# A decoder layer on one core: keys of one token block chosen first, its expert rows fetched two tiles sooner, fewer row products in two later stages

## The chip, the cores and the metric

The kernel runs on one core of one Trainium2 chip. The metric is the time of one execution in microseconds (us), as the device reports it. Engines are called PE (matrix products), DVE (vector), ACT (activation), POOL (GpSimd) and SP (the engine that issues most DMAs).

## What is computed

One layer of a post-norm decoder over 512 tokens of 1024 features, in float32: a mixer, a cross-attention, and then a retrieval of experts (PEER), which takes most of the time and has all of the change. Its core, cut:

```python
q = jnp.einsum('td,de->te', xt, w_query).reshape(n_tok, PEER_HEADS, 2, HALF_KEY)
sc = jnp.einsum('thpk,hpnk->thpn', q, sub_keys)          # 8 heads x 2 halves x 128 keys
va, ia = lax.top_k(sc[:, :, 0], 16)
vb, ib = lax.top_k(sc[:, :, 1], 16)
cand = (va[..., :, None] + vb[..., None, :]).reshape(n_tok, 8, 256)
top, flat = lax.top_k(cand, 16)
expert = ia[flat // 16] * 128 + ib[flat % 16]             # 128 experts for each token
gate = jax.nn.softmax(top, axis=-1)
act = gelu(jnp.einsum('tkd,td->tk', w_down[expert], x))
out = jnp.einsum('tk,tkd->td', gate * act, w_up[expert])
x = layernorm(alpha * x + out)
```

## The kernel before

The 512 tokens are four blocks of 128. Blocks 0 to 2 are computed densely: PE multiplies them with all 16,384 rows of `w_down` in 128 tiles (the down stage), and later with all of `w_up` in 128 tiles (the up stage), and a matrix of gates picks the right products. Block 3, `GB`, is the gathered block: for each of its tokens 128 rows of `w_down`, and later of `w_up`, are fetched by an indirect DMA that POOL issues, and DVE does one dot product for each (`dot`, "a dot" below). The last 16 tokens of block 2 also go by gathered rows.

**The score stage** comes ahead of the down stage. It has 16 units (8 heads, 2 halves). For each unit PE makes the scores, and DVE copies them out of PSUM (L1247) and finds the 16 best keys of each of the four blocks in `top_subkeys` (L991 to L1001), then copies values and places to `v16` and `i16` (L1253, L1255). DVE does it in a loop of four rounds of four units.

**A tile of the down stage.** For tile `u`, counted from 0, SP loads 512 KB into `raw` (a ring of `W4 = 4`), ACT copies the high part to `w_hi` (L1575), POOL subtracts to get the low part `w_lo` (`split_low`, L1536), and PE runs 24 matmuls (L1312 to L1314). ACT then applies gelu (L1581) into `act_t`, which SP stores to `act_d`. In its program for tile `u`, POOL first splits tile `u + 3`, and then issues the gathers that are due. PE's wait for its tile is `pe.wait_ge(split_done, u + 1)`; SP's load of tile `u + 8` waits for the split of tile `u + 4`.

**Choice and rounds.** From tile `LEAD = 11` on, each dense block has `BLOCK_TILES = 33` tiles: 17 for the choice of its experts, 16 for rounds in which its gate matrix is built. The choice is `top_experts` on DVE, which calls `between()` ten times, each time for one dot, so that the rows keep flowing. After it DVE makes the gates and `picks`, and PE turns the picks (`turn_picks`, L1682) ahead of tile `LEAD + 33 b + 15`: tiles 26, 59 and 92. DVE chooses for the gathered block first, ahead of block 0. PE waits for the picks in program order, so a late choice holds up tile 26, 59 or 92. While block 1 or 2 is in its choice stage, the gate matrix of the block before it is stored to `gate_d`, 8 MB in 16 pieces, from ACT's queue.

**When rows are asked for.** `dot_steps` gives each of the dots a tile number, `asked` turns it into the tile in which POOL asks for the row that takes the freed buffer, four rows on (`ROWS = 4` buffers):

```python
gathers = [asked(dots[m - ROWS]) if m >= ROWS else LEAD + m // 2 for m in range(NR)]
...
if r >= ROWS:
    pool.wait_ge(row_free, r - ROWS + 1)
```

So POOL's gather of row `r` waits until dot `r - 4` is done, and what stands behind it in POOL's program, the next split among it, waits too. Rows are counted from 0, and dot `r` is the one that uses row `r`.

Of the kernel before, what the change touches and what calls it, by code (L numbers as in the profile page):

```python
# [4 lines left out]

F32 = mybir.dt.float32
F32R = mybir.dt.float32r
# [13 lines left out]
TB = S // P  # L21
# [960 lines left out]
    return last  # L982


def top_subkeys(nc, k, step, done, s, scores):

    best, place, rest = k["best"], k["place"], k["rest"]
    for b in range(TB):  # L990
        step(nc.vector.max(best[:, s, b, 0:8], scores[:, b, :]))  # L991
    done()
    for b in range(TB):
        step(nc.vector.max_index(place[:, s, b, 0:8], best[:, s, b, 0:8], scores[:, b, :]))
        step(nc.vector.match_replace(rest[:, b, :], best[:, s, b, 0:8], scores[:, b, :], NEG))
    done()
    for b in range(TB):
        step(nc.vector.max(best[:, s, b, 8:16], rest[:, b, :]))
    done()
    for b in range(TB):  # L1000
        step(nc.vector.max_index(place[:, s, b, 8:16], best[:, s, b, 8:16], rest[:, b, :]))  # L1001


# [102 lines left out]
def score_parts(nc, ctx, t, units, ring, next_ring, room):  # L1106
# [18 lines left out]
    x2_split = t["x2_split"]  # L1125
    passed_pool, passed_dve = sem("passed_pool2"), sem("passed_dve2")
    dve_step = sem("dve2_step")
    rounds = NS // RING

    def scores_sp(sp):  # L1130
# [102 lines left out]
            next_ring.high_first(act, s)  # L1233

    def scores_dve(dve):
        steps = Count(dve_step)

        def done():
            dve.wait_ge(dve_step, steps.n)

        with dve.Fori(0, rounds) as r:

            dve.sem_clear(dve_step)
            steps.n = 0
            for s in range(RING):
                dve.wait_ge(ss_done, RING * r + (s + 1))
                nc.vector.tensor_copy(sc[:, s], ps[:, 4 + s, :].rearrange("p (b n) -> p b n", b=TB)  # L1247
                                      ).then_inc(sc_ready, 1)
                held(dve, sc_ready, RING * r + (s + 1), passed_dve)
                top_subkeys(nc, k, steps.up, done, s, sc[:, s])  # L1250
                done()
                unit = bass.ds(RING * r + s, 1)
                steps.up(nc.vector.tensor_copy(t["v16"][:, :, unit, :].rearrange("p b o n -> p b (o n)"),  # L1253
                                               k["best"][:, s]))
                steps.up(nc.vector.tensor_copy(t["i16"][:, :, unit, :].rearrange("p b o n -> p b (o n)"),  # L1255
                                               k["place"][:, s]))
            done()

    return sc_ready, scores_sp, scores_pool, scores_pe, scores_act, scores_dve


DB = TB - 1
# [9 lines left out]
ACTS = 4  # L1272
ROWS = 4
LEAD = 11
BLOCK_TILES = 33
CHOICE_TILES = 17
EXP_TILE = 6
# [37 lines left out]
    return last  # L1315


CHOICE_DOTS = 10
BLOCK_DOTS = tuple(range(1, 18)) + (17,) + tuple(i for i in range(18, 33) for _ in range(1 + (i % 2 or i == 32)))
X_FIRST = 2 * len(BLOCK_DOTS) + 22  # L1320


def dot_steps():

    steps = []
    for b in range(DB):
        steps += [LEAD + BLOCK_TILES * b + i for i in BLOCK_DOTS]
    first = LEAD + BLOCK_TILES * DB
    left = NR - len(steps)
    return steps + [first + i * (TILES - first) // left for i in range(left)]  # L1330
# [12 lines left out]
def program(nc, t, all_units, out, rings):  # L1343
# [6 lines left out]
    with ctx:  # L1350
# [62 lines left out]
        def h_slot(of, s):  # L1413
# [23 lines left out]
        act_step = sem("act4_step")  # L1437
        var_ready, sd_ready, res_ready, out_done = sem("var4_ready"), sem("sd4_ready"), sem("res_ready"), sem("out_done")
        dve_step = sem("dve3_step")
        sc_ready, scores_sp, scores_pool, scores_pe, scores_act, scores_dve = score_parts(  # L1440
            nc, ctx, t, units, query_ring, ring, flat_g[:, 0:8192])
        block = ctx.enter_context(nc.Block())

# [2 lines left out]

        def asked(step):

            in_rounds = step < tail and (step - LEAD) % BLOCK_TILES >= CHOICE_TILES
            return max(LEAD, step + (2 if in_rounds else 1))  # L1450

        gathers = [asked(dots[m - ROWS]) if m >= ROWS else LEAD + m // 2 for m in range(NR)]
        last_round = ROUNDS * DB - XROUNDS
        halves = 2 * ROUNDS

# [73 lines left out]
        @block.gpsimd  # L1529
        def _(pool):  # L1530
            front_pool(pool)
            scores_pool(pool)
            def split_low(u):
                s = u % W4
                pool.wait_ge(hi_done, u + 1)
                nc.gpsimd.tensor_tensor(w_lo[:, s, :], raw[:, s, :], w_hi[:, s, :].bitcast(F32),  # L1536
                                        ALU.subtract).then_inc(split_done, 1)

            def gather(r):

# [12 lines left out]
            for u in range(TILES):  # L1553
                if 0 < u < SPLIT_TILE:
                    split_low(u + W4 - 1)
                if u == LEAD:
                    pool.wait_ge(experts_ready, 1)
                for r in range(NR):
                    if min(gathers[r], TILES - 1) == u:
                        gather(r)  # L1560
            for j in range(TILES):
                if j == 0:
                    for m in range(ROWS - 1):
                        gather(NR + m)
                if j + ROWS - 1 < HK:
                    gather(NR + ROWS - 1 + j)
# [198 lines left out]
        def _(dve):  # L1765
# [118 lines left out]
            step(nc.vector.tensor_copy(numbers[:], k["iota"][:].unsqueeze(2).broadcast_to([P, P, RJ])))  # L1884
            done()
            dve.wait_ge(xb_ready, 1)
            for b in range(DB):
                first = made[0]
                top_experts(nc, step, done, k, b, lambda: dots_until(made[0] + 1),
                            lambda: dve.wait_ge(half_done, halves * b) if b else None,  # L1890
                            lambda: dve.wait_ge(half_free, halves * b) if b else None, picks)
                dve.wait_ge(exp_out, b + 2)

                gates(nc, step, done, k, gparts[:, 0], GSCALE)
                done()
                step(nc.vector.tensor_copy(picks[:, 2], gparts[:, 0]))
                done()
                nc.vector.tensor_tensor(picks[:, 3], gparts[:, 0], picks[:, 2], ALU.subtract).then_inc(picks_ready, 1)
                if b == KEPT:
                    step(nc.vector.scalar_tensor_tensor(out=gparts[:, 1], in0=picks[:, 0], scalar=float(NK),  # L1900
                                                        in1=picks[:, 1], op0=ALU.mult, op1=ALU.add))
                    done()
                    nc.vector.tensor_copy(k["flat"][:], gparts[:, 1]).then_inc(x_picked, 1)
                dots_until(first + CHOICE_DOTS + 2)
                dve.wait_ge(picks_turned, b + 1)
                for i in range(ROUNDS - XROUNDS if b == KEPT else ROUNDS):
                    rho = ROUNDS * b + i
                    q = rho % 2
                    if rho >= 2:
                        dve.wait_ge(half_done, 2 * rho - 2)  # L1910
                    tok = slice(RT * i, RT * i + RT)
                    of = [cols[:, j, tok].rearrange("p (g j) -> p g j", j=RJ).unsqueeze(2).broadcast_to(
                        [P, RT // RJ, P, RJ]) for j in range(4)]
                    many = numbers[:].unsqueeze(1).broadcast_to([P, RT // RJ, P, RJ])
                    nc.vector.tensor_tensor(eq_b[:], many, of[1], ALU.is_equal).then_inc(eq_step, 1)
                    nc.vector.tensor_tensor(eq_a[:, q], many, of[0], ALU.is_equal).then_inc(eq_step, 1)
                    dve.wait_ge(eq_step, 2 * rho + 1)
                    nc.vector.tensor_tensor(gb[:, q, 0], eq_b[:], of[2], ALU.mult).then_inc(gb_step, 1)
                    nc.vector.tensor_tensor(gb[:, q, 1], eq_b[:], of[3], ALU.mult).then_inc(gb_step, 1)
                    dve.wait_ge(eq_step, 2 * rho + 2)  # L1920
                    dve.wait_ge(gb_step, 2 * rho + 2)
                    dve.sem_inc(gb_ready, 1)
                    dots_until(made[0] + (4 if i == 1 else 1 + i % 2))
                dots_until(first + len(BLOCK_DOTS))

            for u in range(tail, TILES):
                dots_until(sum(t0 <= u for t0 in dots))
# [186 lines left out]
```

## Time and profile before

| | us |
|---|---|
| median of 3 runs (1536.8 to 1539.18) | 1538.27 |
| the profiled execution, its own time | 1539.28 |
| its span, first to last instruction | 1537.5 |
| PE busy, share of the span | 1519.9, 99% |
| DVE busy | 1157.1, 75% |
| POOL busy | 755.0, 49% |
| ACT busy | 638.9, 42% |

The span is the time from the first to the last instruction. An engine's busy time is the union of its instructions. The down stage begins at about 437 us of the span and ends at about 1010 us; the choice stage of block 0 is tiles 11 to 27, that of block 1 tiles 44 to 60, that of block 2 tiles 77 to 93.

### The profile page before, as it was taken

Reading aid. Unit: us, or ns where it says so; the run is one execution under the profiler, and the core shown is the slowest. Engines: PE = TensorE matmul, PEld = TensorE weight load, DVE = VectorE, ACT = ScalarE, POOL = GpSimd, SP = SyncE. Lnnn points to the kernel's source line nnn. Section 1 sums busy time; section 2 is a strip of 40 time slices with the busy share of each in tenths; the row PEclk is TensorE's granted clock in tenths of the full one; section 3 lists DMA queues with packets and bytes.
Section 4 is the critical chain, followed back from the end, with each engine's and each line's share of the span. In section 5 each row is a group of like instructions: output and inputs, shape, how many; then the busy total and the mean of one; then the engine's idle time right before and its main releaser. Section 6 shows DMA issues by size and latency. Waiting matters only on the chain.

```text
span 1537.5 us, 23600 instructions
## 1 busy us (share of the span) xinstructions
PE 1519.9 (99%) x8616; PEld 1368.8 (89%) x8616; DVE 1157.1 (75%) x2403; ACT 638.9 (42%) x855; POOL 755.0 (49%) x469
## 2 busy tenths in 40 slices
PE   9999999999999999999999999999999999999996
PEld 8888899889899999999999999988888888888885
DVE  5563262477999978787877785888888888888886
ACT  4323244422234456445644673443333333333333
POOL 1553472224355887878786878632222323222230
PEclk9999999999999999999999999999999999999998
DMA  7622250333246999999899999989999999999981
GB/s 287 228 96 83 98 176 29 110 125 106 84 139 192 338 325 308 347 416 363 307 353 416 355 325 343 378 336 332 358 352 338 352 335 347 354 341 353 373 329 55
DMA packets 146253, 418.24 MB, mean 272 GB/s; under 512 B 18000, under 2 KB 52064, under 8 KB 145888
## 3 DMA queue, kind: packets, MB, share of 16 engines
q1 hardware_dynamic: 100648, 252.84, 47.4%
q0 software_dynamic: 39168, 142.62, 24.9%
q10 hardware_dynamic: 6328, 21.33, 3.5%
q8 instruction: 68, 1.11, 0.3%
q14 instruction: 41, 0.34, 0.1%
HBM read 371.36 MB, written 45.37 MB: 271 GB/s over the span
## 4 chain that ended last, share of the span: by engine, by line
PE 89%; DMA 6%; POOL 2%; DVE 1%; ACT 0%; issue 0%; SPq 0%; ACTq 0%; DVEq 0%
PE ps L1745 11%; PE ps L1744 11%; PE ps L1743 11%; PE ps L1312 8%; PE ps L1313 8%; PE ps L1314 8%; PE ps L429 6%; PE ps L431 6%; PE ps L430 6%; DMA raw<-in_down_t 2%; DMA act_d<-act_t 2%; POOL w_lo L1536 2%; PE ps L1167 1%; PE ps L1168 1%; PE ps L1169 1%; PE ps L1696 1%
## 5 line engine op out<-in xcount | busy, mean ns | idle before, releaser
L1575 ACT ACTIVATE w_hi<-raw 128x1024 fp32r<-128x1024 f32 x252 | 266.5, 1058 | 353.2 <-PE ps L1745 304.0
L1312 PE MATMUL ps<-b_hi,w_hi 128*128 128x368 f32 x1024 | 341.2, 333 | 3.5 <-ACT act_t L1581 3.5
L1313 PE MATMUL ps<-b_lo,w_hi 128*128 128x368 f32 x1024 | 336.6, 329 | 0.0
L1314 PE MATMUL ps<-b_hi,w_lo 128*128 128x368 f32 x1024 | 336.4, 329 | 0.0
L1536 POOL TENSOR_TENSOR w_lo<-raw,w_hi 128x1024 fp32r<-128x1024 f32 x119 | 286.8, 2412 | 72.9 <-ACT w_hi L1575 71.6
L1549 POOL DMA_INDIRECT rows<-in_w_up,expert x128 | 151.4, 1183 | 342.5 <-DVE ps L1864 330.7
L1744 PE MATMUL ps<-w_lo,b_hi 128*128 128x512 f32 x768 | 298.8, 389 | 0.0
L1745 PE MATMUL ps<-w_hi,b_lo 128*128 128x512 f32 x768 | 298.8, 389 | 0.0
L1743 PE MATMUL ps<-w_hi,b_hi 128*128 128x512 f32 x768 | 298.8, 389 | 0.0
L1785 DVE SCALAR_TENSOR_TENSOR rows<-rows,ps 128x1024 f32<-128x1024 f32 x144 | 174.1, 1219 | 80.9 <-DMA rows<-in_w_down,expert 67.5
L1871 DVE TENSOR_TENSOR w_lo<-raw,w_hi 128x1024 fp32r<-128x1024 f32 x133 | 162.9, 1225 | 71.3 <-ACT w_hi L1575 71.3
L1312 PEld LDWEIGHTS ps<-b_hi,w_hi 128*128 128x128 f32 x1024 | 192.1, 188 | 4.4 <-issue 4.3
L1313 PEld LDWEIGHTS ps<-b_lo,w_hi 128*128 128x128 f32 x1024 | 192.3, 188 | 0.0
L1314 PEld LDWEIGHTS ps<-b_hi,w_lo 128*128 128x128 f32 x1024 | 192.1, 188 | 0.0
L1744 PEld LDWEIGHTS ps<-w_lo,b_hi 128*128 128x128 f32 x768 | 144.2, 188 | 30.0
L1745 PEld LDWEIGHTS ps<-w_hi,b_lo 128*128 128x128 f32 x768 | 144.2, 188 | 29.8
L1743 PEld LDWEIGHTS ps<-w_hi,b_hi 128*128 128x128 f32 x768 | 144.2, 188 | 29.8
L1864 DVE SCALAR_TENSOR_TENSOR ps<-rows,gparts,ps 128x1024 f32<-128x1024 f32 x128 | 164.3, 1284 | 0.8
L230 POOL TENSOR_TENSOR w_lo<-raw,w_hi 128x1024 fp32r<-128x1024 f32 x40 | 99.8, 2499 | 115.4 <-ACT w_hi L269 115.2
L1581 ACT ACTIVATE act_t<-ps 128x368 f32<-128x368 f32 x128 | 61.1, 477 | 227.4 <-PE ps L1314 213.6
L1549 POOL DMA_INDIRECT rows<-in_w_down,expert x128 | 124.5, 973 | 44.4 <-DVE rows L1785 18.5
L1592 ACT ACTIVATE gmat<-ps 128x512 f32<-128x512 f32 x96 | 99.0, 1143 | 0.0
(287 smaller groups left out, 2508.2 us busy)
## 6 DMA issues: line engine op xcount, KB each, us to landing
raw<-in_down_t SPq DMA_DIRECT2D x128, 512.0 KB, 5.5
raw<-in_up_t SPq DMA_DIRECT2D x128, 512.0 KB, 5.6
raw<-in_units SPq DMA_DIRECT2D x75, 512.0 KB, 3.3
act_d<-act_t SPq DMA_DIRECT2D x124, 192.0 KB, 6.2
c<-act_d SPq DMA_DIRECT2D x124, 192.0 KB, 5.7
gate_d<-gmat ACTq DMA_DIRECT2D x32, 512.0 KB, 8.3
v<-gate_d SPq DMA_DIRECT2D x16, 512.0 KB, 7.2
i<-gate_d SPq DMA_DIRECT2D x16, 512.0 KB, 7.0
```

The lines of the kernel that those rows point to most:

```text
L1312: nc.tensor.matmul(out, ring.w_hi[:, s, w], b_hi[:, c, 0:T], start=c == 0, stop=False)
L1313: nc.tensor.matmul(out, ring.w_hi[:, s, w], b_lo[:, c, 0:T], start=False, stop=False)
L1314: last = nc.tensor.matmul(out, ring.w_lo[:, s, w], b_hi[:, c, 0:T], start=False, stop=c == KC - 1)
L1536: nc.gpsimd.tensor_tensor(w_lo[:, s, :], raw[:, s, :], w_hi[:, s, :].bitcast(F32), ALU.subtract).then_inc(split_done, 1)
L1549: nc.gpsimd.indirect_dma_start(rows[:, j, :], None, t["w_down"] if r < NR else t["w_up"], bass.IndirectOffsetOnAxis(ap=ids, axis=0)).then_ ...
L1575: nc.scalar.activation(w_hi[:, u % W4, :], raw[:, u % W4, :], ACT.Copy).then_inc(hi_done, 1)
L1743: nc.tensor.matmul(o, hh[:, b, :], w_hi[:, s, c], start=j == 0, stop=False)
L1744: nc.tensor.matmul(o, hh[:, b, :], w_lo[:, s, c], start=False, stop=False)
L1745: last = nc.tensor.matmul(o, hl[:, b, :], w_hi[:, s, c], start=False, stop=j == TILES - 1)
L1785: nc.vector.scalar_tensor_tensor(out=row, in0=row, scalar=1.0, in1=xb, op0=ALU.mult, op1=ALU.mult, accum_out=into).then_inc(row_free, 1)
L1864: nc.vector.scalar_tensor_tensor(out=acc, in0=rows[:, r % ROWS, :].rearrange("p (i c) -> p i c", i=2), scalar=coef[:, j:j + 1], in1=acc, o ...
L1871: nc.vector.tensor_tensor(w_lo[:, s, :], raw[:, s, :], w_hi[:, s, :].bitcast(F32), ALU.subtract).then_inc(split_done, 1)
```

## The change

It does three things.

**In the score stage**, the loop of DVE runs three rounds instead of four. In the last four units (12 to 15) DVE chooses only the keys of block 3, then goes on to the gathered block's `top_experts`. The keys of blocks 0 to 2 of these units are made afterwards (`last_keys`), one unit at a time, with one dot behind each.

**The rows of the gathered block** are asked for from tile 9 (`ASK_FIRST`) instead of 11, and four dots (`EARLY_DOTS`) stand ahead of block 0's choice. From there on each row that POOL asks for in block 0's stage is four later in the row order than it was at the same tile.

**In the choice stages of blocks 1 and 2**, two of the ten calls of `between()` make no dot, and the two steps 6 and 12 ask for no row. The number of dots over all is the same.

```diff
-def top_subkeys(nc, k, step, done, s, scores):
+def top_subkeys(nc, k, step, done, s, scores, blocks=range(TB)):
...
-    for b in range(TB):
+    for b in blocks:
...
-        with dve.Fori(0, rounds) as r:
+        with dve.Fori(0, rounds - 1) as r:
...
+        dve.sem_clear(dve_step)
+        steps.n = 0
+        for s in range(RING):
+            u = RING * (rounds - 1) + s
+            dve.wait_ge(ss_done, u + 1)
+            nc.vector.tensor_copy(sc[:, s], ps[:, 4 + s, :].rearrange("p (b n) -> p b n", b=TB)).then_inc(sc_ready, 1)
+            dve.wait_ge(sc_ready, u + 1)
+            last_keys(dve, s, GB, TB)
+
+    def last_keys(dve, s, b0, b1):
+
+        def done():
+            dve.wait_ge(dve_step, steps.n)
+
+        u = RING * (rounds - 1) + s
+        top_subkeys(nc, k, steps.up, done, s, sc[:, s], range(b0, b1))
+        done()
+        steps.up(nc.vector.tensor_copy(t["v16"][:, b0:b1, u, :], k["best"][:, s, b0:b1]))
+        steps.up(nc.vector.tensor_copy(t["i16"][:, b0:b1, u, :], k["place"][:, s, b0:b1]))
+        done()
...
+ASK_FIRST = 9
+EARLY_DOTS = (10, 11, 12, 13)
...
-CHOICE_DOTS = 10
-BLOCK_DOTS = tuple(range(1, 18)) + (17,) + tuple(i for i in range(18, 33) for _ in range(1 + (i % 2 or i == 32)))
+CHOICE_CALLS = 10
+PASSED_CALLS = ((), (3, 7), (3, 7))
+FIRST_DOTS = tuple(range(1, 18)) + (17,) + tuple(i for i in range(18, 33) for _ in range(1 + (i % 2 or i == 32)))
+BLOCK_DOTS = (FIRST_DOTS,) + 2 * (tuple(i for i in FIRST_DOTS if i not in (6, 12)),)
...
-    steps = []
+    steps = list(EARLY_DOTS)
     for b in range(DB):
-        steps += [LEAD + BLOCK_TILES * b + i for i in BLOCK_DOTS]
+        steps += [LEAD + BLOCK_TILES * b + i for i in BLOCK_DOTS[b]]
...
-            in_rounds = step < tail and (step - LEAD) % BLOCK_TILES >= CHOICE_TILES
-            return max(LEAD, step + (2 if in_rounds else 1))
-
-        gathers = [asked(dots[m - ROWS]) if m >= ROWS else LEAD + m // 2 for m in range(NR)]
+            in_rounds = LEAD <= step < tail and (step - LEAD) % BLOCK_TILES >= CHOICE_TILES
+            return step + (2 if in_rounds else 1)
+
+        gathers = [asked(dots[m - ROWS]) if m >= ROWS else ASK_FIRST + m // 2 for m in range(NR)]
...
-                if u == LEAD:
+                if u == ASK_FIRST:
                     pool.wait_ge(experts_ready, 1)
...
             dve.wait_ge(xb_ready, 1)
+            for s in range(RING):
+                last_keys(dve, s, 0, GB)
+                dots_until(s + 1)
             for b in range(DB):
                 first = made[0]
-                top_experts(nc, step, done, k, b, lambda: dots_until(made[0] + 1),
+                calls = count()
+                top_experts(nc, step, done, k, b,
+                            lambda: dots_until(made[0] + (next(calls) not in PASSED_CALLS[b])),
```

**DVE, end of the score stage.** This is the difference behind the last instruction of the loop: before, DVE went from the loop straight to the gathered block's candidates (L1025); now four units of one block each stand between, of which the first is shown. L1263 is the copy of the scores out of PSUM, L1275 and L1276 the copies to `v16` and `i16`.

```order
+L1263 COPY gmat<-ps 128x512
+L991 MAX gmat<-gmat 128x8
+L994 MAX_INDEX gmat<-gmat 128x8
+L995 MATCH_REPLACE gmat<-gmat 128x128
+L998 MAX gmat<-gmat 128x8
+L1001 MAX_INDEX gmat<-gmat 128x8
+L1275 COPY v<-gmat 128x16
+L1276 CAST i<-gmat 128x16
```

Moved is the work of the other three blocks. It stands now behind `numbers` (L1908, the last instruction ahead of block 0's choice), four times; this is the first of them, with the first of the early dots (L1809) at its end:

```order
L1908 CAST numbers<-iota 128x256
L991 MAX gmat<-gmat 128x8 x3
L994 MAX_INDEX gmat<-gmat 128x8
L995 MATCH_REPLACE gmat<-gmat 128x128
L994 MAX_INDEX gmat<-gmat 128x8
L995 MATCH_REPLACE gmat<-gmat 128x128
L994 MAX_INDEX gmat<-gmat 128x8
L995 MATCH_REPLACE gmat<-gmat 128x128
L998 MAX gmat<-gmat 128x8 x3
L1001 MAX_INDEX gmat<-gmat 128x8 x3
L1275 COPY v<-gmat 128x3x16
L1809 SCALAR_TENSOR_TENSOR rows,dn<-rows,ps 128x1024
```

**POOL, from the start of the down stage.** `w_lo` is the split of a tile, `rows` a gather. Before, POOL's program from tile 1 on (the first eleven splits are those of tiles 4 to 14):

```order
L1536 TENSOR_TENSOR w_lo<-raw,w_hi 128x1024 [waits down_hi_done] x11
L1549 DMA rows<-in_w_down,expert 128x1024 [waits experts_ready]
L1549 DMA rows<-in_w_down,expert 128x1024
L1536 TENSOR_TENSOR w_lo<-raw,w_hi 128x1024 [waits down_hi_done]
L1549 DMA rows<-in_w_down,expert 128x1024 x2
L1536 TENSOR_TENSOR w_lo<-raw,w_hi 128x1024 [waits down_hi_done]
L1549 DMA rows<-in_w_down,expert 128x1024 [waits row3_free]
L1536 TENSOR_TENSOR w_lo<-raw,w_hi 128x1024 [waits down_hi_done]
L1549 DMA rows<-in_w_down,expert 128x1024 [waits row3_free]
L1536 TENSOR_TENSOR w_lo<-raw,w_hi 128x1024 [waits down_hi_done]
L1549 DMA rows<-in_w_down,expert 128x1024 [waits row3_free]
```

And now (its first nine splits are those of tiles 4 to 12):

```order
L1560 TENSOR_TENSOR w_lo<-raw,w_hi 128x1024 [waits down_hi_done] x9
L1573 DMA rows<-in_w_down,expert 128x1024 [waits experts_ready]
L1573 DMA rows<-in_w_down,expert 128x1024
L1560 TENSOR_TENSOR w_lo<-raw,w_hi 128x1024 [waits down_hi_done]
L1573 DMA rows<-in_w_down,expert 128x1024 x2
L1560 TENSOR_TENSOR w_lo<-raw,w_hi 128x1024 [waits down_hi_done]
L1573 DMA rows<-in_w_down,expert 128x1024 [waits row3_free]
L1560 TENSOR_TENSOR w_lo<-raw,w_hi 128x1024 [waits down_hi_done]
L1573 DMA rows<-in_w_down,expert 128x1024 [waits row3_free]
L1560 TENSOR_TENSOR w_lo<-raw,w_hi 128x1024 [waits down_hi_done]
L1573 DMA rows<-in_w_down,expert 128x1024 [waits row3_free] x2
L1560 TENSOR_TENSOR w_lo<-raw,w_hi 128x1024 [waits down_hi_done]
```

The gathers start behind the split of tile 12 instead of 14. Behind the split of tile 16 there are now two gathers, of rows 6 and 8 in this order, and behind that of tile 17 two more, of rows 7 and 9. So the split of tile 17 stands behind the gather of row 8, which waits for dot 4, the first dot inside block 0's choice; before, it stood behind the gather of row 4, which waits for dot 0, at the same place inside that choice.

## Rows read from the trace of the kernel before

**Rows 1.** The page: the span

```profile
span 1537.5 us, 23600 instructions
```

**Rows 2.** Waits, whole span: engine, line, releaser; us in total, times, longest

```profile
PE ps L1312 <- ACT act_t L1581: 3.5, 3, 1.6
...
PE ps L1711 <- DVEq L1828: 0.8, 1, 0.8
...
DVE eq_b L1915 <- PE ps L1682: 13.1, 2, 6.6
```

**Rows 3.** Timeline of PE: start us, us, instruction, idle ahead of it and releaser

```profile
505.03 0.33 PE L1312 MATMUL ps<-b_hi,w_hi 128*128 128x368 f32 x1
...
541.03 0.40 PE L1682 MATMUL ps<-ident_h,picks 128*128 128x128 f16 x4
...
685.86 0.41 PE L1312 MATMUL ps<-b_hi,w_hi 128*128 128x368 f32 x1 [0.56 <-ACT act_t L1581]
...
699.65 0.41 PE L1312 MATMUL ps<-b_hi,w_hi 128*128 128x368 f32 x1 [1.26 <-ACT act_t L1581]
...
837.44 0.41 PE L1312 MATMUL ps<-b_hi,w_hi 128*128 128x368 f32 x1 [1.64 <-ACT act_t L1581]
```

**Rows 4.** Timeline of ACT in block 1's choice stage

```profile
683.13 1.06 ACT L1575 ACTIVATE w_hi<-raw 128x1024 fp32r<-128x1024 f32 x1 [3.15 <-DMA raw<-in_down_t]
```

**Rows 5.** Windows: us, busy us of PE, PEld, DVE, ACT, POOL, clock, DMA share, GB/s

```profile
650.00:702.00 52.00, 50.18 (x302) 49.49 (x301) 43.15 (x78) 19.81 (x26) 37.25 (x23) 1.00 1.03 416
```

**Rows 6.** Timeline of DVE: first copy of the last round, and its last unit

```profile
433.98 0.69 DVE L1247 COPY gmat<-ps 128x512 f32<-128x512 f32 x1 [0.67 <-DVE i L1255]
...
453.20 0.68 DVE L1247 COPY gmat<-ps 128x512 f32<-128x512 f32 x1
454.03 0.87 DVE L991 MAX8 gmat<-gmat 128x8 f32<-128x128 f32 x4
454.94 0.09 DVE L994 MATCH_VALUE_LOAD gmat<-gmat 128x8 f32 x1
...
458.06 0.09 DVE L1001 MATCH_VALUE_LOAD gmat<-gmat 128x8 f32 x1
...
459.35 1.82 DVE L1253 COPY v<-gmat 128x64 f32 x1
...
461.48 0.29 DVE L1025 TENSOR_TENSOR c<-v 128x128 f32<-128x128 f32 x1 [0.21 <-DVE i L1255]
```

**Rows 7.** Timeline of POOL: three splits and three gathers

```profile
458.73 2.39 POOL L1536 TENSOR_TENSOR w_lo<-raw,w_hi 128x1024 fp32r<-128x1024 f32 x1 [1.60 <-ACT w_hi L1575]
...
475.09 2.40 POOL L1536 TENSOR_TENSOR w_lo<-raw,w_hi 128x1024 fp32r<-128x1024 f32 x1 [1.97 <-ACT w_hi L1575]
...
491.20 1.09 POOL L1549 DMA_INDIRECT rows<-in_w_down,expert  x1 [6.05 <-DVE expert L1881]
...
500.91 0.95 POOL L1549 DMA_INDIRECT rows<-in_w_down,expert  x1 [0.16 <-issue]
501.88 2.42 POOL L1536 TENSOR_TENSOR w_lo<-raw,w_hi 128x1024 fp32r<-128x1024 f32 x1
...
535.46 0.95 POOL L1549 DMA_INDIRECT rows<-in_w_down,expert  x1 [1.30 <-DVE rows L1785]
```

**Rows 8.** Timeline of DVE: expert numbers, block 0's choice and its picks

```profile
490.68 0.23 DVE L1881 CAST expert<-gparts 128x128 uint32<-128x128 f32 x1
...
491.91 0.95 DVE L1025 TENSOR_TENSOR c<-v 128x128 f32<-128x128 f32 x4
...
495.59 1.22 DVE L1785 SCALAR_TENSOR_TENSOR rows<-rows,ps 128x1024 f32<-128x1024 f32 x1 [1.59 <-DMA rows<-in_w_down,expert]
...
502.69 1.22 DVE L1785 SCALAR_TENSOR_TENSOR rows<-rows,ps 128x1024 f32<-128x1024 f32 x1 [1.61 <-DMA rows<-in_w_down,expert]
...
535.98 2.95 DVE L1896 CAST picks<-gparts 128x128 f16<-128x128 f32 x1
538.97 0.29 DVE L1898 TENSOR_TENSOR picks<-gparts,picks 128x128 f16<-128x128 f32 x1
```

More of the change, by code:

```diff
@@ L3 @@
 from contextlib import ExitStack
-from itertools import accumulate
+from itertools import accumulate, count
 F32 = mybir.dt.float32
@@ L982, in first_queries @@
     return last
-def top_subkeys(nc, k, step, done, s, scores):
+def top_subkeys(nc, k, step, done, s, scores, blocks=range(TB)):
     best, place, rest = k["best"], k["place"], k["rest"]
-    for b in range(TB):
+    for b in blocks:
         step(nc.vector.max(best[:, s, b, 0:8], scores[:, b, :]))
     done()
-    for b in range(TB):
+    for b in blocks:
         step(nc.vector.max_index(place[:, s, b, 0:8], best[:, s, b, 0:8], scores[:, b, :]))
@@ L996, in top_subkeys @@
     done()
-    for b in range(TB):
+    for b in blocks:
         step(nc.vector.max(best[:, s, b, 8:16], rest[:, b, :]))
     done()
-    for b in range(TB):
+    for b in blocks:
         step(nc.vector.max_index(place[:, s, b, 8:16], best[:, s, b, 8:16], rest[:, b, :]))
@@ L1127, in score_parts @@
     dve_step = sem("dve2_step")
+    steps = Count(dve_step)
     rounds = NS // RING
@@ L1235, in scores_dve @@
     def scores_dve(dve):
-        steps = Count(dve_step)
         def done():
             dve.wait_ge(dve_step, steps.n)
-        with dve.Fori(0, rounds) as r:
+        with dve.Fori(0, rounds - 1) as r:
             dve.sem_clear(dve_step)
@@ L1257, in scores_dve @@
             done()
-    return sc_ready, scores_sp, scores_pool, scores_pe, scores_act, scores_dve
+        dve.sem_clear(dve_step)
[15 more added lines that the diff above has]
+        done()
+    return sc_ready, scores_sp, scores_pool, scores_pe, scores_act, scores_dve, last_keys
 DB = TB - 1
@@ L1315, in down_tile @@
     return last
-CHOICE_DOTS = 10
-BLOCK_DOTS = tuple(range(1, 18)) + (17,) + tuple(i for i in range(18, 33) for _ in range(1 + (i % 2 or i == 32)))
-X_FIRST = 2 * len(BLOCK_DOTS) + 22
+CHOICE_CALLS = 10
+PASSED_CALLS = ((), (3, 7), (3, 7))
+FIRST_DOTS = tuple(range(1, 18)) + (17,) + tuple(i for i in range(18, 33) for _ in range(1 + (i % 2 or i == 32)))
+BLOCK_DOTS = (FIRST_DOTS,) + 2 * (tuple(i for i in FIRST_DOTS if i not in (6, 12)),)
+X_FIRST = len(EARLY_DOTS) + sum(len(x) for x in BLOCK_DOTS[0:2]) + 20
 def dot_steps():
-    steps = []
+    steps = list(EARLY_DOTS)
     for b in range(DB):
-        steps += [LEAD + BLOCK_TILES * b + i for i in BLOCK_DOTS]
+        steps += [LEAD + BLOCK_TILES * b + i for i in BLOCK_DOTS[b]]
     first = LEAD + BLOCK_TILES * DB
@@ L1439, in program @@
         dve_step = sem("dve3_step")
-        sc_ready, scores_sp, scores_pool, scores_pe, scores_act, scores_dve = score_parts(
+        sc_ready, scores_sp, scores_pool, scores_pe, scores_act, scores_dve, last_keys = score_parts(
             nc, ctx, t, units, query_ring, ring, flat_g[:, 0:8192])
@@ L1903, in _ @@
                     nc.vector.tensor_copy(k["flat"][:], gparts[:, 1]).then_inc(x_picked, 1)
-                dots_until(first + CHOICE_DOTS + 2)
+                dots_until(first + CHOICE_CALLS - len(PASSED_CALLS[b]) + 2)
                 dve.wait_ge(picks_turned, b + 1)
@@ L1923, in _ @@
                     dots_until(made[0] + (4 if i == 1 else 1 + i % 2))
-                dots_until(first + len(BLOCK_DOTS))
+                dots_until(first + len(BLOCK_DOTS[b]))
             for u in range(tail, TILES):
```

## The prediction

> **What bounds the kernel now.** I read the page first, then the waits, then the timelines at the places that these name. PE is busy all but 17 us of the span [rows 1], and the whole list of its waits in the down stage has two lines: 3.5 us in three pieces behind ACT's gelu, and 0.8 us behind DVE in an extra round at the end of the stage, which the change doesn't touch [rows 2]. The timeline places the three: 0.56 and 1.26 us in the choice stage of block 1, 1.64 us in that of block 2 [rows 3]. So PE's own work sets the end nearly everywhere. At most 3.46 us can be won by this change, 0.22% of the time, and whatever holds PE anew is lost in full.
>
> Why PE waited there: ACT had stood 3.15 us behind the load of `raw` ahead of the split of a tile's weights [rows 4], and gelu stands behind that on ACT. In this stretch the DMA engines are full, share 1.03 at 416 GB/s [rows 5]: the loads of the tiles, the gathered rows, the stores of the activations and the store of the gate matrix of the block before all meet.
>
> **What the removed rows give.** A row set is 128x1024 in float32, 0.524 MB; at 416 GB/s [rows 5] that is 1.26 us. Two fewer in each stage free 2.5 us, and one of them lies ahead of the first stall. The stalls are 1.82 us in block 1 and 1.64 us in block 2 [rows 3]. So all 3.46 us can go. Against it: the freed time is shared with the gate store, which may only finish sooner. Bounds: 1.0 us (the share of one stream of several) and 3.46. I take 3.4, since the stalls are shorter than the time that is freed. The two dots themselves (1.22 us each, as in [rows 8]) cost DVE nothing here and save nothing: DVE waits for PE's turning of the picks anyway, 13.1 us in two waits, 6.6 the longest [rows 2].
>
> **The score stage.** In the last round a unit of four blocks takes 0.83 us from the copy of the scores to the first MAX, then 0.87 us for the four MAX, 3.12 us for index, replace and the second MAX (454.94 to 458.06), 1.29 us for the last index with its gap, then the two small copies, 0.35 us [rows 6]. A block's share of the middle is 0.22 + 0.77 + 0.27 = 1.26 us. One block alone: 6.15 - 3 x 1.26 = 2.4 us up to the copy to `v`; since the tails of single instructions are no longer hidden by the next, 2.6, and with the copies 2.9 us. Three blocks alone: 5.32 - 1.26 + 0.35 = 4.4 us. So four units cost 4 x (2.9 + 4.4) = 29.2 us where they took 27.5 (433.98 to 461.48), of which 1.6 was the copy at 459.35 held behind POOL's split of 458.73 [rows 6, 7].
>
> DVE reaches the gathered block's candidates at about 433.5 (the loop's 0.67 us branch is gone) + 11.6 + 0.4 = 445.5, 16.0 us sooner than 461.48. The expert numbers follow at 490.9 - 16.0 = 474.9 [rows 8]. POOL comes to its first gather behind the split of tile 12, at 475.09 + 2.40 = 477.5 [rows 7]. Its wait of 6.05 us is gone. That alone is worth nothing: no wait of PE stands in that stretch.
>
> **The opening of block 0.** The gain of 16 us is not kept. Behind the gathered block's choice, at 491.9 - 16.0 = 475.9, come the three other blocks, 4 x 4.4 = 17.6 us, and the four early dots, 4 x 1.2 = 4.8 us. Block 0's choice, which began at 491.91 [rows 8], begins at 498.3 if nothing is held. What is held: the copy to `v` took 1.82 us instead of 0.2 when POOL's split was under way [rows 6, 7], and a conversion issued at 535.98, inside the gather of 535.46 to 536.41 [rows 7], took 2.95 us [rows 8], so it was held 2.5 us past that gather, which is the length of a split. In this stretch POOL is splitting or gathering for 2.4 to 4.3 us of each 4 us tile. There are four copies to `v` and the conversion of `numbers`: by laying them beside POOL's cadence I get 1.7 us for the conversion (475.9 against a split that ends at 477.5), 0.6 for the first copy, 0 or 2.7 for the second, and nothing for the last two, when POOL itself waits for a dot. That is 2.3 to 5.0 us; I take 4.7. So block 0's choice begins at 503.0, and its first dot, which is now dot 4, at 505.1 (the 3.68 us from 491.91 to 495.59 less the 1.59 of waiting [rows 8]) and ends at 506.3.
>
> **Who waits for it.** POOL's gather of row 8 waits for dot 4, and the split of tile 17 stands behind it. Gather 0.95 and split 2.42 [rows 7]: the split ends at 506.4 + 0.95 + 2.42 = 509.8. PE starts tile 17 at 505.03 [rows 3]. It had 0.7 us in hand before (split 501.88 to 504.30 [rows 7]); now it waits 4.8 us. Behind it rows 7 and 9 are asked for in one tile, so the next split comes 4.7 us later where a tile takes 4.0 (36 us for the nine tiles from 505.03 to 541.03 [rows 3]): 0.6 us more. After that POOL needs some 3.5 us a tile (500.91 to 504.30, one gather and one split [rows 7]) and catches up. A second account from the other side: from the start of block 0's first dot to the picks DVE took 43.7 us (495.59 to 539.26), 1.6 of it waiting [rows 8]; from 505.1 this gives 547.2, or 544.5 if the holds of copies inside are shorter, against a PE that wants them at 541.03 + 5.4 = 546.4. So the loss is 5.4 to 6.2 us by either wait, not the sum of both; I take 5.5. With nothing held it is 0.1 at tile 17, 0.8 at tile 18 and up to 1.5 at the picks. With both waits at their worst I put it at 8.
>
> Other parts cost nothing: the early dots find their rows landed (4.4 us from a gather at 491.20 to its dot [rows 7, 8]; the first is asked for at 477.5 and wanted at 482.6), and the gathers of rows 0 to 3 fall where POOL was idle. Every other dot keeps its place.
>
> **A rule beside it.** The Trainium skill, page "SBUF — State Buffer", section "Who interferes with whom", says that VectorE in a two-port mode, which its plain float32 copy between SBUF tensors can be, and GpSimd exclude each other for a whole instruction, and whichever issues first has the port. The copy of 459.35 agrees. By this rule a copy issued during a gather would be next in turn and wait for the rest of that gather alone, under 1 us; the 2.95 us row reads otherwise. Rival 2 is what the rule makes of the time.
>
> **Sum.** Profiled execution 1539.28 + 5.5 - 3.4 = 1541.4. It stands 1.0 above the median of the runs, 1538.27, so against that median the changed kernel comes to 1540.4, 0.14% more. What a measurement of this kernel can tell from no change is about 0.2%, 3.1 us: 1535.2 to 1541.3.
>
> **Rivals.**
> 1. *The opening is hidden.* DVE's copies meet POOL's gaps, and block 0's choice begins at 498.3. Loss 0 to 1.5, gain 3.4: 1534.9 to 1536.4. For it: the last round lost only one such hold, 27.5 us against 4 x 6.5 and the 1.6 of it. Against it: POOL was splitting only 2.4 of 4.0 us then, and now gathers too.
> 2. *Copies wait only for the instruction under way.* The second copy isn't held through the next split; block 0's choice begins near 500.5, and the loss is 3.0: 1537.9.
> 3. *The freed transfers don't reach PE.* The gate store takes them; the opening costs 5.5, the gain is 1.0 or less: 1542.8 to 1543.8. It decides for slower if the gain is under 2.4. For it: several queues share full engines. Against it: each stall is under 2 us, less than the time of the two rows.
> 4. *Nothing comes of either*: both the loss and the gain are near zero, 1538.
>
> **How the numbers follow.** Chances: the forecast (loss 4 to 7, gain full) 0.42, its own range 1538.9 to 1541.9 with a tail above; rival 1 0.24; rival 2 0.14; rival 3 0.17; rival 4 0.03. Below 1535.2 lies most of rival 1 and a little of the rest: 0.22. Above 1541.3 lie rival 3 and a third of the forecast's case: 0.31. The rest, 0.47, is within 0.2%. The range takes in rival 1's lower end, 1534.8, and the loss of 8 us with a gain of 2: 1544.5.
>
> **What would show it.** The page after: expert numbers near 475, POOL's wait at L1573 for them gone; the gather of row 8 with an idle of several us behind a dot, at about 500 to 506; a new wait of PE near 505 behind POOL's split, 3 to 6 us, with perhaps one at the picks of block 0 near 545; no wait of PE in the choice stages of blocks 1 and 2, and ACT's waits for `raw` there shorter. The prediction fails if PE never waits between 500 and 550 (then it is rival 1), if it does but waits over 8 us, or if the stalls of blocks 1 and 2 stay.

## The result, and the profile after

The changed kernel took 1539.84 us, the kernel before 1537.95 us (medians of 16 runs each, 1537.82 to 1543.8 and 1535.49 to 1539.82). The ratio is 1.0015, with a 95% interval of 1.0008 to 1.0022: 1.2 to 3.4 us slower. The profiled execution of the changed kernel took 1540.6 us, with a span of 1538.9, 1.4 us more than before [rows 1].

The mean granted clock of TensorE, which is listed for every execution, was 0.997 or 0.998 in all 16 of the kernel before, and in all 81 that ran beside the experiments below. In the changed kernel it was 0.996 or less in 11 of 16, and the three executions at 0.995 are the three slowest (1541.22, 1541.24 and 1543.8 us). The profiled one, at 0.997, is not among the 11. What lies behind it is told below, behind e5.

First the waits of PE over the whole span (line, releaser; us in total, times, longest), against [rows 2]:

```profile
PE ps L1334 <- POOL w_lo L1560: 3.4, 3, 2.5
...
PE ps L1735 <- DVEq L1852: 1.1, 1, 1.1
PE ps L1334 <- ACT act_t L1605: 0.3, 1, 0.3
```

The 3.5 us behind gelu are down to 0.3, and 3.4 us behind POOL's splits are new. All of PE's waits in the down stage sum to 4.8 us, where it was 4.3: in these two traces the listed waits differ by 0.5 us, less than the spans and less than the medians. PE's timeline places them (start, us, instruction, idle ahead of it), against [rows 3]:

```profile
508.07 0.43 PE L1334 MATMUL ps<-b_hi,w_hi 128*128 128x368 f32 x1 [2.54 <-POOL w_lo L1560]
...
512.85 0.44 PE L1334 MATMUL ps<-b_hi,w_hi 128*128 128x368 f32 x1 [0.52 <-POOL w_lo L1560]
...
545.31 0.40 PE L1706 MATMUL ps<-ident_h,picks 128*128 128x128 f16 x4
...
669.91 0.41 PE L1334 MATMUL ps<-b_hi,w_hi 128*128 128x368 f32 x1 [0.35 <-ACT act_t L1605]
...
818.52 0.40 PE L1334 MATMUL ps<-b_hi,w_hi 128*128 128x368 f32 x1 [0.29 <-POOL w_lo L1560]
```

Tiles 17 and 18 wait, 2.54 and 0.52 us, together the 3.1 us of the opening. The stalls of 0.56, 1.26 and 1.64 us in the choice stages of blocks 1 and 2 are 0.35 and 0.29 now; the 0.29 stands behind a split and is part of the 3.4. No wait stands at the turn of block 0's picks (545.31). ACT's waits for `raw` from 628 to 702 us sum to 16.1 us, the longest 3.4, where it was 19.3 and 4.3. The DMA engines in the choice stage of block 1 are as full as before [rows 5], while PE is busy 51.65 us of the 52 instead of 50.18:

```profile
650.00:702.00 52.00, 51.65 (x313) 51.23 (x312) 40.56 (x91) 21.38 (x29) 37.84 (x22) 1.00 1.03 415
```

POOL's timeline in the opening, against [rows 7]:

```profile
477.98 1.15 POOL L1573 DMA_INDIRECT rows<-in_w_down,expert  x1 [0.17 <-issue]
...
496.07 0.95 POOL L1573 DMA_INDIRECT rows<-in_w_down,expert  x1 [1.37 <-DVE rows L1809]
504.69 0.94 POOL L1573 DMA_INDIRECT rows<-in_w_down,expert  x1 [7.66 <-DVE rows L1809]
505.65 2.36 POOL L1560 TENSOR_TENSOR w_lo<-raw,w_hi 128x1024 fp32r<-128x1024 f32 x1
```

The 6.05 us for the expert numbers are gone, and in their place POOL waits 7.66 us ahead of the gather of row 8, until the dot of 503.21 (dot 4) is done. The split of tile 17 comes right behind, ends at 508.01, and PE starts at 508.07. DVE's timeline of the same stretch, against [rows 6, 8]:

```profile
433.93 0.69 DVE L1263 COPY gmat<-ps 128x512 f32<-128x512 f32 x1 [0.29 <-DVE i L1254]
...
436.36 0.18 DVE L1275 COPY v<-gmat 128x16 f32<-128x16 f32 x1
436.45 0.17 DVE L1276 CAST i<-gmat 128x16 f32<-128x16 uint32 x1
436.65 0.69 DVE L1263 COPY gmat<-ps 128x512 f32<-128x512 f32 x1
...
439.08 0.82 DVE L1275 COPY v<-gmat 128x16 f32<-128x16 f32 x1
...
475.02 0.23 DVE L1905 CAST expert<-gparts 128x128 uint32<-128x128 f32 x1
475.72 2.24 DVE L1101 SCALAR_TENSOR_TENSOR gate<-ex,gsum 128x128 f32<-128x128 f32 x1
...
482.25 0.20 DVE L1275 COPY v<-gmat 128x48 f32<-128x48 f32 x1
483.50 1.22 DVE L1809 SCALAR_TENSOR_TENSOR rows<-rows,ps 128x1024 f32<-128x1024 f32 x1 [0.94 <-DMA rows<-in_w_down,expert]
...
494.23 0.20 DVE L1275 COPY v<-gmat 128x48 f32<-128x48 f32 x1
...
501.25 0.89 DVE L1025 TENSOR_TENSOR c<-v 128x128 f32<-128x128 f32 x4
503.21 1.20 DVE L1809 SCALAR_TENSOR_TENSOR rows<-rows,ps 128x1024 f32<-128x1024 f32 x1
```

The expert numbers are ready at 475.25, 15.7 us sooner than before. Block 0's choice begins at 501.25, 9.3 us later than before.

### The profile page after: what moved, and what is told of

It reads as the page before. It is cut to its first block, busy times and chain, and to the rows that moved or that the text cites. A ratio compares the mean times of both kernels' runs of the same rounds, so it can differ in the third digit from the quotient of the medians.

```text
span 1538.9 us, 23597 instructions
## 1 busy us (share of the span) xinstructions
PE 1519.5 (99%) x8616; PEld 1367.6 (89%) x8616; DVE 1161.1 (75%) x2411; ACT 639.4 (42%) x855; POOL 756.0 (49%) x469
## 4 chain that ended last, share of the span: by engine, by line
PE 83%; DVE 9%; DMA 4%; POOL 2%; issue 1%; ACT 1%; SPq 0%; DVEq 0%; ACTq 0%
PE ps L1768 11%; PE ps L1767 11%; PE ps L1769 11%; PE ps L1334 7%; PE ps L1335 7%; PE ps L1336 7%; PE ps L429 6%; PE ps L431 6%; PE ps L430 6%; POOL w_lo L1560 2%; DMA rows<-in_w_down,expert 2%; PE ps L1720 1%; PE ps L1722 1%; DMA raw<-in_down_t 1%; PE ps L563 1%
## 5 line engine op out<-in xcount | busy, mean ns | idle before, releaser
L1809 DVE SCALAR_TENSOR_TENSOR rows<-rows,ps 128x1024 f32<-128x1024 f32 x144 | 173.9, 1219 | 74.8 <-DMA rows<-in_w_down,expert 54.0
```

What stands on the lines that cost most here:

```text
L1809: nc.vector.scalar_tensor_tensor(out=row, in0=row, scalar=1.0, in1=xb, op0=ALU.mult, op1=ALU.mult, accum_out=into).then_inc(row_free, 1)
```

## The experiments

Each was run beside the kernel before on the same chip: e1 to e4 in one set, e5 to e8 in a second, e9 and e10 in a third. A median of one kernel moves by up to a microsecond from one set to the next, and the waits of one trace by as much or more. So the ratio is read beside the waits, and neither alone. Where an interval holds 1, no difference from the kernel before is shown.

| kernel | this, median us | before, median us | ratio | 95% interval |
|---|---|---|---|---|
| e1 fewer rows alone | 1537.46 | 1537.58 | 1.0002 | 0.9993 to 1.0011 |
| e2 keys and early dots alone | 1541.58 | 1537.58 | 1.0026 | 1.0016 to 1.0035 |
| e3 rows asked for later | 1538.22 | 1537.58 | 1.0001 | 0.9992 to 1.0011 |
| e4 keys alone | 1537.39 | 1537.58 | 0.9999 | 0.999 to 1.0008 |
| e5 even copies | 1542.11 | 1537.71 | 1.0032 | 1.002 to 1.0045 |
| e6 three early dots | 1536.13 | 1537.71 | 0.9993 | 0.9984 to 1.0002 |
| e7 two early dots | 1535.68 | 1537.71 | 0.9989 | 0.998 to 0.9998 |
| e8 fewer rows, keys, no early dots | 1538.81 | 1537.71 | 1.0007 | 0.9998 to 1.0017 |
| e9 two early dots, one row fewer | 1535.29 | 1537.39 | 0.9986 | 0.9977 to 0.9995 |
| e10 as e7 | 1536.5 | 1537.39 | 0.9991 | 0.9982 to 1.0 |

**The parts alone: e1, e2, e4.** e1 is the kernel before with the third part of the change:

```diff
+BLOCK_DOTS = (FIRST_DOTS,) + 2 * (tuple(i for i in FIRST_DOTS if i not in (6, 12)),)
+X_FIRST = sum(len(x) for x in BLOCK_DOTS[0:2]) + 20
...
+                            lambda: dots_until(made[0] + (next(calls) not in PASSED_CALLS[b])),
```

> The kernel before with the third part of the change alone: two dots and two rows fewer in the choice stages of blocks 1 and 2; the four rows go to the end of the down stage, 25 dots there instead of 21. Theory (the freed DMA time removes the stalls of the choice stages, and the opening is the only cost of the change): the opening is as before, no PE wait between 500 and 550 us; PE's waits in the choice stages of blocks 1 and 2 fall from 3.5 us to 0.6 or less; 1534.5 to 1536, 0.15 to 0.2% faster than before. Rival (the stalls fell in the changed kernel because block 0's stage had drained four rows sooner, not because rows were left out): the waits stay near 3.5 us, no change. Second rival: the four rows cost their time at the end of the stage, where DVE and the extra rounds wait for each other: PE's wait ahead of the extra round, 0.8 us before, grows by 2 us or more.

It was no faster. Its waits of PE:

```profile
PE ps L1713 <- DVEq L1830: 2.0, 1, 2.0
...
PE ps L1745 <- DVE b_lo L1853: 0.8, 1, 0.8
PE ps L1312 <- ACT act_t L1583: 0.7, 2, 0.4
```

In this trace the stalls of the choice stages are 0.7 us and not 3.5, as the theory had it. But PE then waited 2.0 us ahead of the extra round (0.8 before) and 0.8 us for the first tile of the up stage, where it had not waited: 2.0 us more in sum, as the second rival had it. Four rows more at the end of the stage, 25 dots instead of 21, take back most of what the choice stages gave.

e2 is the changed kernel without that part:

```diff
-PASSED_CALLS = ((), (3, 7), (3, 7))
+PASSED_CALLS = ((), (), ())
-BLOCK_DOTS = (FIRST_DOTS,) + 2 * (tuple(i for i in FIRST_DOTS if i not in (6, 12)),)
+BLOCK_DOTS = 3 * (FIRST_DOTS,)
```

> The changed kernel without its third part: keys of block 3 first, rows asked for from tile 9, four early dots, and all ten dots in each choice stage (17 dots at the end of the stage instead of 21). Theory (opening and choice stages are separate): PE waits 3.1 us around tile 17 as in the changed kernel, and 3.5 us in the choice stages as in the kernel before; 1538 + 3.1 = 1541, 0.2% slower than before. Rival (the early dots relieve the later stages): the opening costs the same, but the later waits are under 1.5 us; 1539.

It was 4.0 us slower by the medians (1541.58 against 1537.58). PE's waits:

```profile
PE ps L1334 <- POOL w_lo L1560: 2.9, 1, 2.9
PE ps L1334 <- ACT act_t L1605: 2.3, 3, 1.3
```

The 2.9 us are those of tile 17. The 2.3 us stand in the later choice stages: less than 3.5, more than the rival's 1.5. The new wait stands in the opening, and against this kernel the third part is worth 1.7 us (1541.58 to 1539.84, two sets of runs).

e4 has the keys in the new order and the first rows from tile 9, and nothing else (the third part is taken out as in e2, in lines that are not shown):

```diff
-EARLY_DOTS = (10, 11, 12, 13)
+EARLY_DOTS = ()
...
                 last_keys(dve, s, 0, GB)
-                dots_until(s + 1)
```

> The changed kernel without early dots and without its third part: keys of block 3 first and the first four rows asked for from tile 9; all else as before. Theory (experts that are known 16 us sooner are worth nothing, and the early dots are what makes DVE late): POOL's wait for the expert numbers is gone, no new wait of PE in the opening, picks of block 0 ready at about 539.5 to 541, at most 0.5 us of wait at their turn; time as before within 0.1%. Rival (the split of the keys into two passes costs by itself): picks later than 541.3 us and PE waits there for 1 us or more. Second rival (the earlier experts are worth something): faster than before by over 0.1%.

It took the time of the kernel before. DVE's and PE's timelines:

```profile
536.44 0.29 DVE L1926 TENSOR_TENSOR picks<-gparts,picks 128x128 f16<-128x128 f32 x1
...
540.52 0.40 PE L1706 MATMUL ps<-ident_h,picks 128*128 128x128 f16 x4
```

The picks of block 0 are ready 3.8 us ahead of their turn, where it was 1.8 before [rows 3, 8]: I had expected them later, and no cost of the two passes over the keys shows. Experts that are known 16 us sooner are worth nothing by themselves, as forecast. e2 is this kernel with the four early dots, in the same set of runs, and is 4.2 us slower (1541.58 against 1537.39). So the early dots make the opening dear.

**Which wait: e3.** The rows of block 0's choice are asked for one tile later, which puts the gather of row 8 behind the split of tile 17:

```diff
+        def tile_of(j):
+
+            return asked(dots[j]) + (j >= len(EARLY_DOTS) and dots[j] < LEAD + CHOICE_TILES)
+
-        gathers = [asked(dots[m - ROWS]) if m >= ROWS else ASK_FIRST + m // 2 for m in range(NR)]
+        gathers = [tile_of(m - ROWS) if m >= ROWS else ASK_FIRST + m // 2 for m in range(NR)]
```

> The changed kernel, with the rows of block 0's choice asked for one tile later, so that the gather of row 8, which waits for dot 4, stands behind the split of tile 17 and no longer ahead of it. Theory (two waits for one late DVE, the larger counts): the wait of PE at tile 17 goes, and PE waits instead at the turn of block 0's picks, which come at about 544.5 us where PE is at 541.3: 3 us there, so the time stays that of the changed kernel within 1 us. Rival (the order of POOL's program alone costs the 3.1 us): no wait in its place, about 3 us faster than the changed kernel, 1536.5 to 1537.

```profile
543.14 0.33 PE L1710 MATMUL ps<-ident_h,picks 128*128 128x128 f16 x3 [2.02 <-DVE picks L1931]
```

The wait at tile 17 is gone, and PE waits 2.02 us at the turn of the picks instead: the second wait stood behind the first, as the theory has it. It is the shorter one, though. The median is 1.6 us below the changed kernel's (1538.22 against 1539.84), where the theory expected 1 us at most and the rival about 3; the two come from different sets of runs, and their intervals against the kernel before overlap. So both accounts seem to hold in part: DVE is late by some 2 us for the picks, and POOL's order makes 3 of it.

**What holds a copy: e5.** The copy to `v` of three blocks becomes one of two and one of one:

```diff
-        steps.up(nc.vector.tensor_copy(t["v16"][:, b0:b1, u, :], k["best"][:, s, b0:b1]))
+        for c0, c1 in ((b0, b1),) if b1 - b0 == 1 else ((b0, b0 + 2), (b0 + 2, b1)):
+            steps.up(nc.vector.tensor_copy(t["v16"][:, c0:c1, u, :], k["best"][:, s, c0:c1]))
```

> The changed kernel, with the copy to v of three blocks behind each of the four later key passes written as two copies, of two blocks and of one. In the changed kernel's trace the copies of three blocks took 0.20 us each, even at 482.25 and 494.23 with POOL's split under way, while copies of one and of four blocks were held to the end of a split. Theory (an odd number of blocks keeps the copy off the port that POOL uses, an even one doesn't): the copies of two blocks are held, 2 to 4 us in all, block 0's choice begins that much later than 501.25 us, PE's wait at tile 17 grows from 2.5 to 4.5 or more; 1541.5 to 1543. Rival (what holds a copy is the moment of its issue, not its shape): only the four extra copies of 0.1 to 0.2 us count, PE's wait at tile 17 grows by 0.6 us at most; 1540 to 1540.5.

DVE's copy of the second unit, the split of POOL that it met, and PE at tile 17:

```profile
487.81 2.38 DVE L1276 COPY v<-gmat 128x32 f32<-128x32 f32 x1
```

```profile
487.70 2.43 POOL L1561 TENSOR_TENSOR w_lo<-raw,w_hi 128x1024 fp32r<-128x1024 f32 x1
```

```profile
509.53 0.68 PE L1335 MATMUL ps<-b_hi,w_hi 128*128 128x368 f32 x1 [5.04 <-POOL w_lo L1561]
```

A copy of two blocks issued 0.11 us into a split took 2.38 us and ended with it; the copies of three blocks at 482.25 and 494.23 in the changed kernel took 0.20 us inside the splits of 480.40 and 492.28. Those came late in their splits, though. A later trace, of e10, has a copy of three blocks 0.45 us into one:

```profile
488.81 2.44 POOL L1564 TENSOR_TENSOR w_lo<-raw,w_hi 128x1024 fp32r<-128x1024 f32 x1
```

```profile
489.26 0.20 DVE L1275 COPY v<-gmat 128x48 f32<-128x48 f32 x1
```

And copies of one block that came as late in a split as those two were held to its end (0.82 us at 439.08). So the shape decides, and the rival is out. PE's wait doubled to 5.04 us, and the median is 1542.11. Of the 2.5 us more of wait, 1.5 are the later end of the split (509.47 instead of 508.01); the rest is that PE was 1.0 us further in this trace when it came to tile 17.

**What a wait costs beside its length.** The traces of e1, e2, e3 and e5 have one stretch each in which the granted clock is 0.50, the 1.2 GHz level, instead of 1.00. It begins behind PE's longest wait (2.0, 2.9 and 2.0 us in e1, e2 and e3) or inside it (5.0 us in e5), and lasts 3.4 us, in e5 6.8 us. These are 509 to 512 us in the kernel before and in e2:

```profile
509.00:512.00 3.00, 3.00 (x20) 3.00 (x19) 2.96 (x12) 1.19 (x2) 2.84 (x2) 1.00 0.96 341
...
509.00:512.00 3.00, 3.00 (x12) 3.00 (x11) 2.97 (x11) 0.00 (x0) 2.99 (x2) 0.50 0.95 340
```

PE is as busy, and starts 12 matmuls instead of 20. From the start of tile 17 to the turn of the picks e2 took 37.7 us (507.60 to 545.27), with no wait in between, where the kernel before took 36.0 [rows 3]: 1.7 us beside the 2.9 of the wait. The changed kernel's own trace keeps 1.00 behind its wait of 2.54 us, and so do the other traces behind their waits, which are of 1.7 us and less. But the clocks that are listed for its 16 executions suggest that most of them had such a stretch: 0.996 is what the traces of e1, e2 and e3 have, with one each. How much of its median this makes is not shown: its 11 executions at 0.996 or less have a median of 1540.03 us, the other five 1539.64.

**A better version: e6 to e10.** e4 left 3.8 us in hand at the turn, room for some early dots. e6 to e10 keep e3's order of POOL and the third part of the change, but for e8, which has the changed kernel's order.

```diff
-EARLY_DOTS = (10, 11, 12, 13)
+EARLY_DOTS = (10, 11, 12)          # e6;  (10, 11) in e7, e9 and e10;  () in e8
...
-                dots_until(s + 1)
+                dots_until(min(s + 1, len(EARLY_DOTS)))
```

> The changed kernel with three early dots instead of four, and block 0's rows asked for a tile later as in the kernel above that did only this; the fourth row goes to the end of the stage (22 dots there). Theory (DVE has time for some of the early dots: without any the picks stood ready at 536.7 us, 3.8 before their turn, with four at 543.0): picks at about 541.5, PE waits 0 to 1 us at their turn, under 1.5 us in the later choice stages, about 1 us at the extra round; 1536 to 1537, 0.05 to 0.1% faster than before. Rival (each early dot costs its 1.2 us whatever their number): 1537.5 or more, as with four.

> The same with two early dots, and two rows more at the end of the stage than the changed kernel (23 dots there). Theory: no wait of PE in the opening, picks at about 540; later choice stages under 1.5 us; at the extra round 1 to 1.5 us; 1535.5 to 1537. Rival (the later stages' waits are as long without the removed rows as with them in most executions): no faster than before, 1537.5.

> The changed kernel without early dots: keys of block 3 first, first rows from tile 9, two rows fewer in each later choice stage, all four of them at the end (25 dots). Theory (four rows more at the end of the stage cost about 2 us there, as they did with the kernel before's opening): PE's waits at the extra round and at the first tile of the up stage 2 to 3 us in sum, later choice stages under 1 us; 1537 to 1538, no difference from before. Rival (the end's cost came from the trace of one execution): 1535.5 or less.

e6's trace shows the picks again, with a wait of 1.09 us at 541.67, and 0.8 us behind a split in the choice stage of block 1; waits and time are as its theory had them, but its interval holds 1. e7 waited 0.9 us for the picks, which was not expected: DVE stood 2.50 us ahead of its first dot, for which the profile names no releaser (in e10, the same kernel, it was 1.42 us for the row, and PE had no wait there). With two dots it gave the best of the first eight medians. e8 shows the other end, with 25 dots behind the choice stages:

```profile
PE ps L1334 <- ACT act_t L1605: 1.9, 2, 1.5
PE ps L1735 <- DVEq L1852: 1.7, 1, 1.7
PE ps L1767 <- DVE b_lo L1875: 1.4, 1, 1.4
```

As in e1, the extra round and the first up tile take 3.1 us here. The later choice stages still cost 1.9 us, with the rows left out, where under 1 was expected. The kernel is 1.1 us above the one before by the medians, not clear of noise. That made the question of e9: one row fewer in each later stage, so that the end of the stage has its 21 dots.

```diff
-PASSED_CALLS = ((), (3, 7), (3, 7))
+PASSED_CALLS = ((), (3,), (3,))
-BLOCK_DOTS = (FIRST_DOTS,) + 2 * (tuple(i for i in FIRST_DOTS if i not in (6, 12)),)
+BLOCK_DOTS = (FIRST_DOTS,) + 2 * (tuple(i for i in FIRST_DOTS if i != 6),)
```

> The kernel with two early dots, with one dot and one row fewer (step 6) in each later choice stage instead of two, so that the end of the stage has 21 dots as the kernel before. Theory (each row at the end costs PE some 0.3 us there, and each row left out of a choice stage saves up to 1 us): PE's wait at the extra round 0.8 us instead of 1.3, the later choice stages 1.5 to 2.5 us instead of 1.2; 1536 to 1537, between the kernel before and the one with two rows fewer. Rival (one row is enough, since it alone keeps the tiles' loads ahead): 1535.5 or less.

> The kernel with two early dots once more, for a narrower interval. Theory (the parts add up: opening at 0 to 1 us, later choice stages 1 to 1.5 us instead of 3.5, extra round 0.5 us more): 1535.5 to 1536.5, 0.05 to 0.15% faster than before. Rival (the first result was chance): 1537.5, no difference.

e9 is the fastest of all, 1535.29 us, 0.05 to 0.23% below the kernel before. In its profiled execution, of span 1532.5 us, the longest single wait of PE in the down stage was 0.09 us, and the picks were ready before their turn:

```profile
539.87 0.29 DVE L1931 TENSOR_TENSOR picks<-gparts,picks 128x128 f16<-128x128 f32 x1
...
540.45 0.40 PE L1710 MATMUL ps<-ident_h,picks 128*128 128x128 f16 x4
```

That is the time of its rival, that one row left out is enough. e10 agrees with e7 that two early dots gain little, 0 to 0.18%. That e9 beats e7 is not shown, their intervals overlap; and as the best of ten, from a single set of runs, it may owe part of its lead to chance.

## Why the prediction was right, and where its steps were off

The forecast was 1540.4 us and 0.14% more; measured are 1539.84 and 0.15%. By its own steps:

- **PE sets the end, and at most 3.46 us can be won.** Right in the main: what came and went are waits of PE. But a wait can also take the clock with it (e2: 2.9 us of wait and 1.7 behind it), and for that the sum has no term.
- **Expert numbers at 474.9, worth nothing.** Right: 475.25, and e4 takes the time of the kernel before.
- **One block alone 2.9 us, three blocks 4.4 us.** Right: 2.72 us (433.93 to 436.65), and 4.4 us for the later ones, from 478.20 to 482.56.
- **Holds of 4.7 us.** The size was off, and its make-up. Held was the product of the gates, 2.24 us instead of 0.29, which I had not counted; the conversion behind it then was free. The copies of three blocks were never held, where I had 3.0 us of the 4.7. And dot 0 waited 0.94 us for its row, which I had put at nothing. In sum 2.9 us, so that block 0's choice began at 501.25 and not at 503.0.
- **The split of tile 17 waits for dot 4.** Right, by its place, its releaser and its chain: dot 4 ended at 504.41, the split at 508.01. Predicted were 506.3 and 509.8, and 4.8 us for PE; it was 2.54, plus 0.52 for the next (0.6 predicted). The difference is the split's end, 1.8 us sooner, and PE, which came to the tile some 0.5 us later.
- **Two accounts of one loss.** Right in kind (e3), but the picks were not as late as the first wait: ready at 544.45 with the turn at 545.31.
- **Opening 5.5 us.** The trace has 3.1. The median of e2 is 4.0 us above the kernel before and 4.2 above e4, and e2's trace has the clock's 1.7 us in it.
- **Gain 3.4 us.** The trace has 2.8 (3.46 less 0.35 and 0.29). The medians give 1.7 against e2. By itself (e1) no gain shows, and e8, which has it, is 1.4 us above e4, which hasn't (two sets of runs): four more dots at the end of the stage cost about as much as the stalls did. I had called the other places of the dots free; in the changed kernel they were nearly so, because the early dots had taken the four rows, and that is what the early dots buy.

So the opening was too large by 1.5 (medians) to 2.4 us (trace) and the gain by 1.7 or 0.6, and the errors cancelled in part: 5.5 - 3.4 = 2.1 was predicted, and 1.9 measured. The mechanism was right in the path and the waits; that the number fits so well was luck, the more so as the clock was not thought of. In the opening rival 2 came nearer than the forecast: it had block 0's choice at 500.5 and a loss of 3.0, and the trace has 501.25 and 3.1, if not for the rival's reason.

On rival 2 and its rule: what decides is the shape of the copy, not only the moment (e5). The Trainium skill has this on another page, "VectorE: DVE Perf Modes", section "What auto-detection actually checks": a copy between SBUF tensors takes the two-port mode if the outermost dimensions of source and destination are both even or equal. In these copies the blocks lie side by side in the source, so that it is one run of 16, 32, 48 or 64 elements, while the destination is one to four runs of 16. For three blocks the outermost dimensions are then 48 and 3, neither both even nor equal. Copies of one, two and four blocks were held, those of three were not, so these traces agree. In the other point the row stands: a conversion issued at 541.17, inside a gather of 540.65 to 541.60, again took 2.95 us, up to the end of the split that followed. No run here tells why it isn't next in turn.

What stays open: whether leaving out the rows is what shortens the stalls of the later choice stages. The three traces with all rows there have 3.5 us (before), 2.3 (e2) and 1.5 (e4); the eight with two rows fewer in each stage have 0.6 (changed), 0.7, 1.0, 0.2, 0.8, 1.2, 1.9 and 0.3 (e1, e3, e5 to e8, e10). So the stalls are shorter on the whole, but e4 and e8 stand the other way round, and one trace for each kernel doesn't tell more. The 3.5 us of the first trace, on which the forecast of the gain rests, are the most of any trace.

## What to carry to other kernels

Where an in-order engine serves two masters, work that is asked for ahead must not stand ahead of work that the bound engine needs: gathers that wait for a late consumer held the split of the next tile here, and moving them by one tile removed that wait. Ahead of spending a slack, look for the second wait behind the first, and measure how much each gives: here two early dots cost PE nothing at the picks in two traces (e9, e10) and 0.9 us in a third (e7), three cost 1.1 us (e6) and four 2.0 (e3). Look at the clock behind a long wait as well as at the wait. Work taken out of a full stage has to be put somewhere; its new place has a price that can be as large as the gain (e1, e8), so change the amount in small steps (e9).

## What the runs showed of the hardware

- A float32 copy of DVE from SBUF to SBUF of one, two or four blocks of 16 elements that meets a tensor-tensor of POOL ends with it: 0.82, 2.38 and 1.82 us instead of about 0.2 (439.08 in the changed kernel, 487.81 in e5, 459.35 before). With three blocks it takes 0.20 us under the same split (489.26 in e10).
- A product of two SBUF operands, L1101, is held as well, 2.24 us instead of 0.29, behind the split of 475.42.
- The DMA engines stayed full, 415 and 416 GB/s at a share of 1.03, with and without the two rows: the other transfers took what the rows left, and PE's stalls were shorter in that trace all the same.
- Behind waits of PE of 2.0 to 5.0 us the granted clock was 0.50 for 3.4 us (e1, e2, e3) or 6.8 us (e5), and 12 matmuls started where it had been 20; behind one of 2.54 us in the changed kernel's trace it stayed at 1.00.
